# Opening of a decoder step: order of the first tiles, the second unit's sum and scale, and GpSimd making most tiles

## What was changed

On ScalarE and VectorE, tile 0's high and low part come ahead of the second unit's sum and scale, and the pair's `block_sum` of that unit stands a step later on TensorE. GpSimd multiplies tiles 1, 2, 3 and then the odd ones from 5 on by `RB`; VectorE keeps tile 0 and the even ones from 4 on. GpSimd makes its first three tiles ahead of the store of `x0T`. The halves of the first two weight units are prepared in another order (unit 0 first half, unit 1 first half, unit 0 second half, unit 1 second half), and the counts that wait for them (`parts_made`) and the third unit's load (`w_ready` 3 in place of 2) follow that order. The third unit's sum stands behind tile 8 in place of tile 7.

```diff
--- before.py
+++ after.py
@@ -75,6 +75,11 @@
     return isinstance(x, int) and x == 0
 
 
+def parts_made(u, c):
+
+    return 1 + u + 2 * c if isinstance(u, int) and u < 2 else 2 * u + 1 + c
+
+
 def head_unit_at(h, j):
 
     k = j - 2
@@ -395,6 +400,10 @@
         def tile(buf, n):
             return buf[:, n, :] if isinstance(n, int) else buf[:, ds(n, 1), :].rearrange("p a n -> p (a n)")
 
+        def tile_made(n):
+
+            return (t_odd, n if n < 3 else n // 2 + 2) if n in (1, 2) or n % 2 else (t_even, n // 2 if n else 1)
+
         def bank4(b, w=P):
             return b[:, 0:4 * w].rearrange("p (a n) -> p a n", a=4)
 
@@ -465,7 +474,7 @@
             def weights(u, j, src, col):
 
                 if not (isinstance(u, int) and u < 2):
-                    sp.wait_ge(w_ready, 2 * u - 2)
+                    sp.wait_ge(w_ready, 3 if isinstance(u, int) and u == 2 else 2 * u - 2)
                 alone(sp)
                 sp.dma_start(W[:, j % 2, :, :], src[:, :, ds(col, P)]).then_inc(w_staged[j % 2], 16)
 
@@ -629,7 +638,7 @@
 
                 uses = at_fn(*base, 0), at_fn(*base, 1)
                 for s in range(NK + LAG):
-                    if s == 0 and second is not None:
+                    if s == 1 and second is not None:
                         block_sum(uses[1][0], 1, second)
                     if s == total_step:
                         block_sum(at_fn(*base, 2)[0], 2, total)
@@ -638,7 +647,7 @@
                         if not 0 <= k < NK:
                             continue
                         if k % (NK // 2) == 0:
-                            pe.wait_ge(w_ready, 2 * uses[j][0] + 1 + 2 * k // NK)
+                            pe.wait_ge(w_ready, parts_made(uses[j][0], 2 * k // NK))
                         if k == 0:
                             pe.wait_ge(pp_free[j], 8 + half)
                         if j == 0:
@@ -1271,13 +1280,15 @@
             nc.scalar.copy(RB[:, 0:SEQ], B0[:])
             nc.scalar.copy(RB[:, SEQ:TOK], B1[:, 0:EXT]).then_inc(rb_ready, 1)
             unit_high(head_unit_at(0, 0), 0, (0,))
-            unit_sum(head_unit_at(0, 1), 1)
             for n in range(NK):
-                act.wait_ge(t_even, n + 1)
+                act.wait_ge(*tile_made(n))
                 A(parts(H, n)[0], tn[:, n % 3, :], ACT.Copy, scale=GV[:, G_A + n:G_A + n + 1]).then_inc(x_hi, 1)
-                if 1 <= n < 4:
-                    unit_high(head_unit_at(0, n // 2), n // 2, (n % 2,))
-                if n == 7:
+                if n == 0:
+                    unit_sum(head_unit_at(0, 1), 1)
+                if n in (1, 3, 5):
+                    j = 1 if n != 3 else 0
+                    unit_high(head_unit_at(0, j), j, (n // 2 and 1,))
+                if n == 8:
                     unit_sum(head_unit_at(0, 2), 2)
                 if n == 13:
                     unit_high(head_unit_at(0, 2), 2, (0,), 1)
@@ -1878,7 +1889,7 @@
                 for c in halves_:
                     ks = slice(c * NK // 2, (c + 1) * NK // 2)
                     high, low = w_parts(j % 2)
-                    dve.wait_ge(w_hi, 2 * at[0] + c + 1)
+                    dve.wait_ge(w_hi, parts_made(at[0], c))
                     STT(out=low[:, ks], in0=W[:, j % 2, ks], scalar=SCL[:, j % 4, 0:1], in1=high[:, ks], op0=ALU.mult,
                         op1=ALU.subtract).then_inc(w_ready, 1)
 
@@ -1898,17 +1909,17 @@
 
             x_tile(0)
             unit_low(head_unit_at(0, 0), 0, (0,))
-            x_tile(1)
-            unit_scale(head_unit_at(0, 1), 1, 0, B3[:, 100:101])
             for n in range(NK):
-                if 0 < n < NK - 1:
+                if n > 2 and n % 2 and n < NK - 1:
                     x_tile(n + 1)
                 dve.wait_ge(x_hi, n + 1)
                 STT(out=parts(H, n)[1], in0=tn[:, n % 3, :], scalar=GV[:, G_A + n:G_A + n + 1], in1=parts(H, n)[0], op0=ALU.mult,
                     op1=ALU.subtract).then_inc(h_ready, 1)
-                if n in (1, 2, 7):
-                    q = n if n < 7 else 3
-                    unit_low(head_unit_at(0, q // 2), q // 2, (q % 2,))
+                if n == 0:
+                    unit_scale(head_unit_at(0, 1), 1, 0, B3[:, 100:101])
+                if n in (1, 4, 6):
+                    j = 1 if n != 4 else 0
+                    unit_low(head_unit_at(0, j), j, (n // 2 and 1,))
                 if n == 11:
                     unit_scale(head_unit_at(0, 2), 2, 0, B3[:, 300:301])
             unit_low(head_unit_at(0, 2), 2, (0,))
@@ -2781,9 +2792,21 @@
             for b in range(2):
                 pool.wait_ge(pp_free[b], 8)
             pool.wait_ge(xe_kept, 2)
+            pool.wait_ge(rb_ready, 1)
+
+            def x_tile(n):
+                if n >= 3:
+                    pool.wait_ge(h_ready, n - 2)
+                alone(pool)
+                G.tensor_tensor(tn[:, n % 3, :], O[:, n, :], RB[:], ALU.mult).then_inc(t_odd, 1)
+
+            for n in (1, 2, 3):
+                x_tile(n)
             for m in range(NK // 4):
                 alone(pool)
                 G.dma_start(x0T[4 * m:4 * m + 4].rearrange("n p t -> p n t"), O[:, 4 * m:4 * m + 4, :]).then_inc(x0_out[m and 1], 16)
+            for n in range(5, NK, 2):
+                x_tile(n)
             pool.wait_ge(w_staged[1], 32)
             for s in range(SR):
                 load_state(0, s)
```

## The computation

```python
def rmsnorm(x, g):
    xf = x.astype(jnp.float32)
    y = xf * lax.rsqrt(jnp.mean(xf * xf, axis=-1, keepdims=True) + RMS_EPS)
    return (y * g.astype(jnp.float32)).astype(x.dtype)

def gla_layer(x, s0, norm_w, w_in, w_gk2, b_gk2, onorm, w_out, chunk):
    h = rmsnorm(x, norm_w)
    proj = h @ w_in
    q, k, v, gate, glr = jnp.split(proj, [...], axis=-1)
    ...
```

## The kernel as it stood

| what | value |
| --- | --- |
| time, median of 3 runs | 1760.16 us (1758.58 to 1762.39) |
| the profiled execution's own time | 1758.94 us |
| its span | 1757.3 us |
| PE busy | 1709.8 us (97%) |
| DVE busy | 1090.9 us (62%) |
| ACT busy | 897.2 us (51%) |
| POOL busy | 219.7 us (13%) |
| chain that ended last | PE 91%, DVE 5%, issue 2%, ACT 1% |

### One profiled run, no edit

The page is one execution under the profiler, slowest core; times in us unless marked ns, Lnnn a source line. Parts: engine busy times, 40 slices in busy tenths (PEclk is TensorE's granted clock), DMA queues, the critical chain, the costliest instruction groups (busy, mean ns, idle before and its releaser), DMA issues.

```text
span 1757.3 us, 36436 instructions
## 1 busy us (share of the span) xinstructions
PE 1709.8 (97%) x14217; PEld 1334.2 (76%) x14217; DVE 1090.9 (62%) x2499; ACT 897.2 (51%) x1369; POOL 219.7 (13%) x305
## 2 busy tenths in 40 slices
PE   6999999999999999999999999999999999999996
PEld 4888876787677867786677777787777877778885
DVE  7634846585558556875766874666766667673433
ACT  7545642564345445543345664655665556564442
POOL 1410010111011101101106102011001100011111
PEclk8999999999999999999999999999999999999998
DMA  9523323552265316652545433233233332234432
GB/s 312 151 79 97 85 55 93 165 175 79 61 186 180 83 45 187 199 158 55 165 135 182 165 110 103 83 85 84 72 84 84 84 84 73 77 112 123 115 92 102
DMA packets 270549, 204.56 MB, mean 116 GB/s; under 512 B 8116, under 2 KB 254080, under 8 KB 269136
## 3 DMA queue, kind: packets, MB, share of 16 engines
q1 hardware_dynamic: 251200, 131.78, 27.0%
q0 software_dynamic: 19232, 71.13, 12.0%
HBM read 168.11 MB, written 38.80 MB: 118 GB/s over the span
## 4 chain that ended last, share of the span: by engine, by line
PE 91%; DVE 5%; issue 2%; ACT 1%; DMA 0%; POOL 0%; SPq 0%; POOLq 0%; DVEq 0%; ACTq 0%
PE PP L621 61%; PE PP L879 8%; PE PP L650 3%; PE BS L524 2%; PE B L1072 2%; PE BS L783 2%; PE B L754 2%; PE BS L718 1%; PE B L524 1%; PE BS L1031 1%; PE PP L1165 1%; DVE W L1882 1%; PE B L805 1%; PE BS L781 1%; DVE O L1887 1%
## 5 line engine op out<-in xcount | busy, mean ns | idle before, releaser
L621 PE MATMUL PP<-H,W 128*128 128x280 f16 (+1 forms) x8640 | 1052.4, 281 | 0.7 <-ACT AR L1593 0.7
L621 PEld LDWEIGHTS PP<-H,W 128*128 128x128 f16 x8640 | 833.6, 98 | 185.2 <-issue 20.0
L1251 ACT ACTIVATE W<-W,SCL 128x1024 f16<-128x1024 f32 x240 | 262.6, 1138 | 271.3 <-DVE SCL L1813 229.9
L1882 DVE SCALAR_TENSOR_TENSOR W<-W,SCL 128x1024 f16<-128x1024 f32 x240 | 309.5, 1299 | 120.0 <-ACT W L1251 115.8
L1240 ACT ACTIVATE wjunk<-W 128x2048 bf16<-128x2048 f32 x120 | 227.8, 1898 | 21.2 <-DMA W<-in_w_in_a 9.5
L879 PE MATMUL PP<-O,W 128*128 128x280 f16 x1536 | 189.3, 283 | 0.9 <-DVE O L1887 0.7
L879 PEld LDWEIGHTS PP<-O,W 128*128 128x128 f16 x1536 | 147.5, 98 | 40.8 <-issue 7.1
L1641 ACT ACTIVATE AR<-AR,QF 128x128 f32<-128x128 f32 x128 | 61.6, 482 | 59.7 <-DVE AR L2489 59.7
L2081 DVE SCALAR_TENSOR_TENSOR AR<-AR,B 128x512 f32<-128x512 f32 x32 | 23.9, 747 | 76.7 <-PE B L754 51.2
L621 PE MATMUL PP<-O,W 128*128 128x280 f16 x576 | 69.7, 282 | 0.5 <-DVE AR L2401 0.5
L1386 ACT COPY AR<-BS 128x512 f32<-128x512 f32 (+1 forms) x20 | 11.7, 585 | 110.2 <-PE BS L783 89.1
(11 more groups left out here) (362 smaller groups left out, 1918.5 us busy)
## 6 DMA issues: line engine op xcount, KB each, us to landing
W<-in_w_in_a SPq DMA_DIRECT2D x48, 1024.0 KB, 6.0
W<-in_w_in_b SPq DMA_DIRECT2D x32, 1024.0 KB, 6.0
out<-AR POOLq DMA_DIRECT2D x36, 512.0 KB, 4.3
AR<-in_state_gla POOLq DMA_DIRECT2D x32, 512.0 KB, 5.9
W<-in_w_out_b SPq DMA_DIRECT2D x16, 1024.0 KB, 5.9
W<-in_w_out_a SPq DMA_DIRECT2D x16, 512.0 KB, 5.4
W<-in_w_out_a SPq DMA_DIRECT2D x32, 256.0 KB, 3.9
W<-in_w_kv SPq DMA_DIRECT2D x8, 1024.0 KB, 6.0
```

The source lines that it names most:

```text
L621: last = mm(PP[j % 2][:, c, 0:cols], w[:, k, :], x[:, c * cols:(c + 1) * cols], start=s_, stop=e)
L1251: A(w_parts(j % 2)[0][:, ks], W[:, j % 2, ks], ACT.Copy, scale=SCL[:, j % 4, 0:1]).then_inc(w_hi, 1)
L1882: STT(out=low[:, ks], in0=W[:, j % 2, ks], scalar=SCL[:, j % 4, 0:1], in1=high[:, ks], op0=ALU.mult, op1=ALU.subtract).then_inc(w_ready, 1)
```

## A guess before measuring

It took the opening as bound by the supply of normalised tiles, then TensorE's matmuls. An earlier start, against late weights and about 1 us of lower clock, summed to about +2.5 us: 1762.6 us, range 1757.5 to 1767.0.

## Timing with the edit

About level: a run takes 0.47% more time than it did.

The changed kernel takes 1768.39 us (median of 5; 1767.58 to 1769.09) where the kernel before took 1759.58 (median of 5 beside it). The ratio is 1.0047, 95% interval [1.0036, 1.0059]: about 8.8 us slower, outside the stated range. The profiled span grew from 1757.3 to 1767.2 us, 9.0 of these 9.9 us in the opening: the first product behind the pair (one of the low-rank total, line 578 before and 587 after) starts at 69.37 us instead of 60.34, and behind it, from 70 to 400 us, neither trace shows a wait of TensorE.

The account below looks back on a forecast made before the run.

Parts of the forecast that it names:

- the store's move: Opening: the residual's copy to memory, issued at 22.61, goes from about 30 us and overlaps the third unit's weights.
- the later request: Opening: the first unit's second low half comes near 37 us, not 32.70, so the third unit's weights are requested later.
- the wait in which they end: Paired projection: ScalarE's third-unit sum stands ahead of tile 9, wanted near 45.6 us; TensorE waits until about 49.7.
- what GpSimd's products do to VectorE's instructions: Opening: GpSimd's nine tiles priced at about 1.4 us each, VectorE dropping nine products of 0.73 us; no slowing counted.
- The failed step: Opening: third unit's weights wanted from 37 us, estimated to reach ScalarE's sum at 46 instead of 41.93.
- the forecast's chain: Opening: weights at 46 us, TensorE waiting until about 49.7, then 11.9 us of work, ending near 61.6.
- its 3.7 us for the sum and tile 9: Paired projection: the stretch from the weights at 46 us to TensorE's restart at about 49.7.
- its 11.9 us for the remaining products: Paired projection: TensorE's work after its wait to about 49.7 us, ending near 61.6.
- the lower clock: TensorE in the paired projection: about 1 us added to the end near 61.6 us.
- The gain that was counted: Opening: first product near 28.6 us, fourth tile near 35.1 instead of 36.6, clock up sooner; at most 2 to 2.5 us.
- strongest way to a loss: Opening: weights land at 48 us, the clock falls again during the wait, about 6.5 us lost, 1766.7 us; slower 0.36.

Follow-up runs that it names:

- the kernel with the later sum: Changed kernel with the third unit's sum behind tile 13 on ScalarE, its scale and first high half behind the tiles: 1767.03 us, ratio 1.0038.

## Review

### Why the prediction was wrong

It named the store's move and the later request, and the wait in which they end, and sized them too small; it put what GpSimd's products do to VectorE's instructions at nothing; and it counted a gain that the runs did not show.

**The main cause.** The store of the activations, moved behind three GpSimd products, left the DMA engines idle between 27 and 30 us (0 GB/s, before 378) and then shared them with the third unit's weights. These landed 10.7 us after their request, at 51.2 us, and ScalarE, which must sum them ahead of tile 9, waited 3.46 us; TensorE stood still for 4.00 us and came back at its lower clock (granted 0.50 from 54 to 58 us). With the store put back first and nothing else undone, the changed kernel took 1764.36 us instead of 1768.39; the weights were requested as late, at 40.85, and ScalarE did not wait for them. With all products on VectorE, holding the store back cost 7.2 us (1767.92 against 1760.68), and the load took 12.7 us instead of 6.2. Held back until that load had landed, the store hit the next load instead: ScalarE waited 7.89 us there and the kernel took 1769.24 us. In the kernel before, the store was issued from 22.61, 10.2 us ahead of that load, and its last part landed by 38.6 at the latest, so that it met at most the first 5.8 us of the load: that took 9.1 us there, more than the 6.2 us with no store under way, and ScalarE waited 1.13 us for it. So the change made a cost larger that was partly there already. The Trainium skill states in "DMA: Bandwidth & Descriptors", section "Queues, rings and completion order", that a DMA engine takes turns between the queues that have work for it; the near doubling of the load's time beside the store agrees with this.

**The failed step.** The prediction had the third unit's weights requested near 37 us and landed at 46. They were requested at 40.55 and landed at 51.2. Some 3 of the first 3.5 us can be added up from VectorE's durations, which the prediction took as they were before: three of the instructions on the way to that request, the low parts of the first tile and of tile 3 and one low half of the weights, ran beside GpSimd's products and took about 1.9 us instead of 0.80 (the tiles) and 2.17 instead of 1.28 (the half). This is read off the trace and not measured apart: with all products back on VectorE, which then has them to make itself, the request came at 38.93. The other 1.7 us are the load itself, 10.7 us where 9 were counted. From there the forecast's chain holds: 51.2 plus its 3.7 us for the sum and tile 9 and its 11.9 us for the remaining products make 66.8; the pair ended at 69.4. Of these 2.6 us about 2 are the lower clock, where 1 was counted: the 102 products that were left take some 12.5 us at the full clock (12 in 1.60 with the store first, 90 in 10.88 before), and took 14.6.

**What GpSimd's products cost beside the store.** 3.7 us with the store first (1764.36 with them, 1760.68 without), next to nothing (1768.39 and 1767.92) with the store late, since ScalarE's wait for the weights then covers it. With the store first, the first product came at 31.21 us with the products on GpSimd and at 28.58 with them on VectorE, and the pair ended 3.7 us later (65.04 and 61.34). The prediction priced them at 1.4 us each and took nine products of 0.73 us off VectorE; their own time is right (1.36 alone), but VectorE paid as well. The Trainium skill's page "SBUF — State Buffer", section "Who interferes with whom", says that a VectorE instruction with two inputs in SBUF and a GpSimd instruction that reads SBUF use one shared port, and that the one that comes second waits. The traces agree in kind: only VectorE instructions that overlap a GpSimd product are long, by 0.9 to 1.2 us, and ScalarE's instructions (0.76 us) are not. By that rule the products on GpSimd save VectorE nothing where VectorE is the one that comes second. In the trace it lost those 0.9 to 1.2 us there, more than the 0.73 us of a product of its own.

**The gain that was counted.** The prediction expected 2 to 2.5 us from an earlier start. With the new order alone (all products on VectorE, the store first) the first product did start at 28.58 us, as forecast, and the fourth tile came at about 36 us, where 35.1 was forecast; yet the kernel took 1760.68 us, ratio 1.0005 [0.9996, 1.0015]. The second unit's scale was not removed but moved between the first and the second tile (TensorE waited 2.26 us there), and the clock that rose sooner (0.97 from 38 to 42 us, 0.50 before) let TensorE overtake the tiles and wait 0.89 and 1.44 us for them. In the changed kernel even the early start failed: the first tile's low part, stretched by GpSimd, ended at 30.76 us, later than before.

**What the sum of waits says.** From the end of the opening's sums (about 25 us) TensorE was idle 7.2 us before the pair ended in the kernel before (3.65, 1.69, 0.88, 0.98) and 14.1 us in the changed one (5.84, 1.61, 0.47, 0.89, 1.26, 4.00). TensorE's timeline of the kernel before:

```profile
28.43 0.16 PE L551 MATMUL B<-WSUM,ones 128*128 128x1 bf16 x1 [3.65 <-issue]
30.28 2.96 PE L650 MATMUL PP<-H,W 128*128 128x280 f16 x12 [1.69 <-DVE H L1907]
34.12 1.58 PE L650 MATMUL PP<-H,W 128*128 128x280 f16 x6 [0.88 <-DVE H L1907]
...
49.62 10.88 PE L650 MATMUL PP<-H,W 128*128 128x280 f16 x90
60.34 0.28 PE L578 MATMUL BS<-OS,ones 128*128 128x1 f32 x2
```

That is 6.9 of the 9.0 us by which the pair ends later; the other 2.1 us fit the lower clock behind the 4.00 us pause, as 12 products took 2.98 us there and 1.60 with the store first. By the medians of the runs, putting the store first takes off 4.0 us, and putting the products back on VectorE as well another 3.7; what is left, 1.0 us (1760.68 against 1759.71), is not told from noise. The new order of halves by itself makes the third request later (38.93 us with all else undone, 32.79 before); how much of the loss it adds when the store is late was not measured apart.

**The other side.** The prediction's strongest way to a loss was told rightly: weights late, the clock falling during the wait, 1766.7 us. It had a chance of 0.36 for all losses over 0.2%, and its price was 1.7 us short; with some 3 us for VectorE's stretched instructions in the sum, the landing at 46 us becomes 49, and the prediction's own sum would have told a loss.

### What to carry to other kernels

In this kernel a bulk store that nothing waits for cost most where it met a load that is waited for; before moving it, look at the DMA share in its old place and in its new one, and at which load comes next. Work given to GpSimd is priced also by what VectorE does meanwhile, not by GpSimd's own duration alone. A sum or a check on a loaded buffer, placed in an engine's program among the steps that feed TensorE, turned a late load into a stop here; moving it later helps only if what hangs on it has slack as well.

### What the runs showed of the hardware

- A VectorE scalar_tensor_tensor of 128x560 float32 took 0.80 us alone and 1.90 beside a GpSimd tensor_tensor of the same shape; one of 128x1024 took 1.28 and 2.17, a tensor_tensor of 128x560 0.73 and 1.90; the GpSimd product took 1.36 alone and up to 2.34.
- A 1 MB load of weights took 6.2 us, and 10.7 and 12.7 with a 4.5 MB store from GpSimd's queue under way (9.1 where the store had been issued 10 us ahead of it). A late store cost as much as 7.2 us, and no wait for the store itself showed.
- A pause of 1.6 us on TensorE in all (0.53 and 1.09, in the kernel with the later sum) was followed by 24 products in 4.69 us instead of 3.02, with the granted clock at 0.81 over 62 to 70 us.
